# Inverse deviation of y's channel normalisation: one power of 128x512 on GpSimd in place of ScalarE's root and VectorE's reciprocal

## The chip, the cores and the metric

The kernel runs on the 8 cores of one Trainium2 chip. Each core computes one sequence of the batch, and the cores exchange nothing. The metric is the device time of one execution in microseconds (us), that of the slowest core; lower is better.

## The reference

x has 8 sequences of 4096 positions and 1024 channels. One layer is computed, then a final RMSNorm. The branch that the change touches is the first of the two:

```python
def layernorm(x, g, b):
    x32 = x.astype(jnp.float32)
    mu = jnp.mean(x32, axis=-1, keepdims=True)
    xc = x32 - mu
    var = jnp.mean(xc * xc, axis=-1, keepdims=True)
    return (xc * lax.rsqrt(var + EPS)).astype(x.dtype) * g + b

def conformer_conv_branch(val, glu, z, conv_w, conv_b, ln_g, ln_b, w_out):
    a = val * jax.nn.sigmoid(glu)
    y = ... causal depthwise convolution of a, width 31 ... + conv_b
    y = jax.nn.silu(layernorm(y, ln_g, ln_b))
    y = y * jax.nn.silu(z)
    return y @ w_out
```

With h = RMSNorm(x) * (1 + scale) + shift, one projection h @ W_in of 8192 columns gives val, glu, z of branch A, u, v, z of branch B, and the two merge gates. Branch B is GELU(u) times a causal 128x128 position mixing of LayerNorm(GELU(v)), times SiLU(z). Then sigmoid(gA) * yA + sigmoid(gB) * yB goes through W_o, is gated, and is added to x.

## The kernel before

All engines run programs that are written out by hand, with semaphores between them; no scheduler moves anything. Each engine works through its own list in order, and a wait at the head of the list holds everything behind it.

The work of a core has three stages. The first (tiles i = 0 to 7 of 512 positions each) makes h and the gated input of the convolution. The second (64 steps) makes v, the convolution y and the mixing. The third, which is where the change lies, runs again over 8 tiles of 512 positions. In it TensorE computes jobs. A job is a group of 8 matmuls of 128x128 by 128x512 that accumulate into one of 8 PSUM banks; jobs take the banks in turn, and a job starts only when the bank of the job 8 before it has been read out (`take`, `freed_by`). The jobs of a tile, from `pe_order`:

- zb (8 jobs, with the 8 out jobs of the tile before in their midst), u (8), then za.
- After the first za (tiles 1 to 7; after the third in tile 0) the two stat jobs. They sum, over the 1024 channels, y and y squared with a matrix of ones, each value split in a high and a low bf16 part, and leave the sums for the 512 positions, the same on all 128 partitions.
- The rest of za (7 jobs, 5 in tile 0), then gb and yb in turn (16 jobs), then ga and ya in turn (16 jobs). ya needs the whole normalised y.

Between stat and ya lies the normalisation. VectorE makes the mean (L885, into meanB), its square (L888, msqB), the variance (L892, rstdB) and the variance plus EPS (L896, rstdB). ScalarE takes the root (L614, from rstdB to msqB). VectorE takes the reciprocal (L899, from msqB to rstdB). Then, for each of the 8 blocks j of 128 channels, GpSimd subtracts the mean (L1052, into one of two buffers t32a), VectorE multiplies by rstdB (L906, into one of two buffers t32b), ScalarE applies scale, bias and SiLU (L621, into ys), and VectorE multiplies with the SiLU gate (L911, for the last block L915).

ScalarE's list matters for TensorE. Per j it has the read-out of za j (L618), then L621 of block j, and only after all 8 of these pairs the read-outs of gb (L626). So za j + 1 keeps its bank until block j has been multiplied by rstdB. The bank of za 1 is the one that the first yb job takes, that of za 2 goes to the second gb job, and so on, up to the bank of gb 0, which the fifth gb job takes.

GpSimd's list in this stage is, per tile, 7 sums of squares (L1045), some powers of 128x1 for the residual rows (L950, `rstd`, the exponent is the column neghalf that holds -0.5), and the 8 subtractions of the mean, which begin after semaphore dve_ln has reached 5 * i + 5, that is, after the reciprocal. t32a shares its memory with sq (the squares), and t32b with hilo (the bf16 parts that the stat jobs read).

Of the kernel before, what the change touches and what calls it, by code (L numbers as in the profile page):

```python
# [8 lines left out]
ALU = mybir.AluOpType  # L9
AF = mybir.ActivationFunctionType  # L10
# [6 lines left out]
T = 512  # L17
# [5 lines left out]
SEMS = ("ld_const", "ld_wst", "ld_bs", "ld_bgate", "ld_gfin", "ld_y",  # L23
        "pe_row", "act_row", "pool_cast", "pe_mod", "pe_tr", "pe_gate", "pe_val", "pe_v", "pe_conv", "pe_mix", "pe_zb", "pe_u", "pe_stat",
        "pe_za", "pe_gb", "pe_yb", "pe_ga", "pe_ya", "pe_out",
        "act_xn", "act_vn", "act_hT", "act_sg", "act_v", "act_conv", "act_zb", "act_u", "act_sq", "act_hi", "act_sqrt",
        "act_za", "act_ysilu", "act_gb", "act_ga", "act_fin", "pool_fin",
        "dve_init", "dve_ada", "dve_mod", "dve_hT", "dve_stat", "dve_xn", "dve_aT", "dve_wsm", "dve_cb",
        "dve_gacc", "dve_gate", "dve_wo", "dve_vn", "dve_mix", "dve_sz", "dve_su", "dve_s1", "dve_lo",
# [102 lines left out]
def freed_by(job):  # L132

    kind, i, n = job
    if kind == "mod":
        return MOD_FREE[n]
    if kind == "row":
        return ("act_row", n + 1)
    if kind == "tr":
        return h_ready(i, n)  # L140
    if kind == "conv":
        return ("act_conv", 16 * i + 2 * n + 2)
    if kind == "stat":
        return ("dve_ln", 5 * i + 1 + 2 * n)
    name = {"gate": "act_sg", "val": "dve_aT", "v": "act_v", "mix": "dve_mix", "zb": "act_zb", "u": "act_u",
            "za": "act_za", "gb": "act_gb", "yb": "dve_ms", "ga": "act_ga", "ya": "dve_mb",
            "out": "dve_res"}[kind]
    return (name, 8 * i + n + 1)

def build_nc():
# [22 lines left out]
    with ExitStack() as stk:  # L174
        sem = {n: stk.enter_context(nc.semaphore(n)) for n in SEMS}
# [45 lines left out]
        rstdB = at("rstdB", Z + 34 * KB, [128, T], F32)  # L221
        msqB = at("msqB", Z + 36 * KB, [128, T], F32)
# [15 lines left out]
        neghalf, a_col, shift_col = small[:, 0:1], small[:, 8:16], small[:, 16:24]  # L238
# [252 lines left out]
        def scalar_program(act):  # L491
            on = Waits(act)
# [23 lines left out]
            for half in range(2):  # L516
                on.wait_ge("pe_row", half + 1)
                act.activation(out=srow[0:1, half * 512:(half + 1) * 512], in_=bank("row", 0, half)[0:1, :],
                               func=AF.Copy).then_inc(sem["act_row"], 1)
# [24 lines left out]
            for g in range(8):  # L544
                for t in range(8):
                    u = t // 2
                    if g == 0 and t == 0:
# [4 lines left out]
                                   in_=bank("v", g, t)[:, :], func=AF.Gelu).then_inc(sem["act_v"], 1)  # L552
# [42 lines left out]
            for i in range(NT):  # L595
                for j in range(8):
                    if j < 4:
                        on.wait_ge(*(("dve_mb", 8 * (i - 1) + j + 5) if i > 0 else ("dve_aT", 61 + j)))
                    else:
                        on.wait_ge("dve_sz", 8 * i + j - 3)  # L600
                    on.wait_ge("pe_zb", 8 * i + j + 1)
                    act.activation(out=sg[j % 4][:, :], in_=bank("zb", i, j)[:, :],  # L602
                                   func=AF.Silu).then_inc(sem["act_zb"], 1)
                    squares(i, j)
                for j in range(8):
                    on.wait_ge(*(("dve_su", 8 * i + j - 3) if j >= 4 else ("dve_sz", 8 * i + j + 5)))
                    on.wait_ge("pe_u", 8 * i + j + 1)
                    act.activation(out=sg[j % 4][:, :], in_=bank("u", i, j)[:, :],
                                   func=AF.Gelu).then_inc(sem["act_u"], 1)
                    squares(i, 8 + j)  # L610
                    if j == (7 if i == 0 else 5):
                        high_parts(i)
                on.wait_ge("dve_ln", 5 * i + 4)
                act.activation(out=msqB[:, :], in_=rstdB[:, :], func=AF.Sqrt).then_inc(sem["act_sqrt"], 1)  # L614
                for j in range(8):
                    on.wait_ge(*(("dve_ys", 8 * i + j - 3) if j >= 4 else ("dve_su", 8 * i + j + 5)))
                    on.wait_ge("pe_za", 8 * i + j + 1)
                    act.activation(out=phases(sg[j % 4][:, :]), in_=by_phase(bank("za", i, j)[:, :]),  # L618
                                   func=AF.Silu).then_inc(sem["act_za"], 1)
                    on.wait_ge("dve_lnmul", 8 * i + j + 1)  # L620
                    act.activation(out=ys[:, j, :], in_=t32b[j % 2][:, :], func=AF.Silu,  # L621
                                   bias=col(C_CLB, j), scale=col(C_CLG, j)).then_inc(sem["act_ysilu"], 1)
                for j in range(8):
                    on.wait_ge(*(("dve_ms", 8 * i + j - 3) if j >= 4 else ("dve_ys", 8 * i + j + 5)))
                    on.wait_ge("pe_gb", 8 * i + j + 1)
                    act.activation(out=phases(sg[j % 4][:, :]), in_=by_phase(bank("gb", i, j)[:, :]),  # L626
                                   func=AF.Sigmoid).then_inc(sem["act_gb"], 1)
                for j in range(8):
                    on.wait_ge(*(("dve_mb", 8 * i + j - 3) if j >= 4 else ("dve_ms", 8 * i + j + 5)))
                    on.wait_ge("pe_ga", 8 * i + j + 1)  # L630
                    act.activation(out=phases(sg[j % 4][:, :]), in_=by_phase(bank("ga", i, j)[:, :]),  # L631
                                   func=AF.Sigmoid).then_inc(sem["act_ga"], 1)
# [6 lines left out]
        def vector_program(dve):  # L639
            on = Waits(dve)  # L640
# [98 lines left out]
            for kc in range(4, 8):  # L739
# [4 lines left out]
                              op=ALU.add).then_inc(sem["dve_mod"], 1)  # L744
            dve.tensor_tensor(out=a_col[:, :], in0=bmod[:, 16:32:2], in1=cols[:, C_BSC * 8:C_BSC * 8 + 8],
                              op=ALU.add).then_inc(sem["dve_stat"], 1)
# [3 lines left out]
                                     in1=cols[:, C_GPRE * 8:C_GPRE * 8 + 8], op0=ALU.add,  # L750
# [7 lines left out]
            for i in range(NT):  # L758
                if i == 1:
                    on.wait_ge("ld_wst", 32)  # L760
                    dve.tensor_tensor(out=wsTm[:, :, :], in0=wst_f.ap().rearrange("p (h t) -> p h t", h=8),
                                      in1=maskT[:, :].unsqueeze(1).to_broadcast([128, 8, 128]),
                                      op=ALU.mult).then_inc(sem["dve_wsm"], 1)
# [100 lines left out]
            for i in range(NT):  # L864
# [9 lines left out]
                for j in range(8):  # L874
# [6 lines left out]
                    if j == (7 if i == 0 else 6):  # L881
# [2 lines left out]
                on.wait_ge("pool_sub", 8 * i)  # L884
                dve.tensor_scalar(out=meanB[:, :], in0=bank("stat", i, 0)[:, :], scalar1=1.0 / D, scalar2=None,  # L885
                                  op0=ALU.mult).then_inc(sem["dve_ln"], 1)
                on.wait_ge("dve_ln", 5 * i + 1)
                dve.tensor_tensor(out=msqB[:, :], in0=meanB[:, :], in1=meanB[:, :],  # L888
                                  op=ALU.mult).then_inc(sem["dve_ln"], 1)
                on.wait_ge("dve_ln", 5 * i + 2)  # L890
                on.wait_ge("pe_stat", 2 * i + 2)
                dve.scalar_tensor_tensor(out=rstdB[:, :], in0=bank("stat", i, 1)[:, :], scalar=1.0 / D,  # L892
                                         in1=msqB[:, :], op0=ALU.mult,
                                         op1=ALU.subtract).then_inc(sem["dve_ln"], 1)
                on.wait_ge("dve_ln", 5 * i + 3)
                dve.tensor_scalar(out=rstdB[:, :], in0=rstdB[:, :], scalar1=0.0, scalar2=EPS, op0=ALU.max,  # L896
                                  op1=ALU.add).then_inc(sem["dve_ln"], 1)
                on.wait_ge("act_sqrt", i + 1)
                dve.reciprocal(out=rstdB[:, :], in_=msqB[:, :]).then_inc(sem["dve_ln"], 1)  # L899
                on.wait_ge("dve_ln", 5 * i + 5)  # L900
                for j in range(8):
                    on.wait_ge("pool_sub", 8 * i + j + 1)
                    if j < 2:
                        on.wait_ge("pe_stat", 2 * i + 2)
                    on.wait_ge("act_ysilu", 8 * i + j - 1)
                    dve.tensor_tensor(out=t32b[j % 2][:, :], in0=t32a[j % 2][:, :], in1=rstdB[:, :],  # L906
                                      op=ALU.mult).then_inc(sem["dve_lnmul"], 1)
                    if j > 0:
                        on.wait_ge("act_ysilu", 8 * i + j)
                        on.wait_ge("act_za", 8 * i + j)  # L910
                        dve.tensor_tensor(out=ys[:, j - 1, :], in0=ys[:, j - 1, :], in1=sg[(j - 1) % 4][:, :],  # L911
                                          op=ALU.mult).then_inc(sem["dve_ys"], 1)
# [29 lines left out]
        def gpsimd_program(pool):  # L942
            on = Waits(pool)
# [94 lines left out]
            for i in range(NT):  # L1038
                for j in range(1, 8):
                    if i > 0 and j in (3, 5, 7):  # L1040
                        rstd((j - 3) // 2, 5)
                    on.wait_ge("act_sq", 8 * i + j + 1)
                    if j > 1:
                        on.wait_ge("pool_s2", 7 * i + j - 1)
                    pool.tensor_tensor(out=S2[:, :], in0=S2[:, :], in1=sq[j % 2][:, :],  # L1045
                                       op=ALU.add).then_inc(sem["pool_s2"], 1)
                if i > 0:
                    rstd(3, 5)
                for j in range(8):
                    on.wait_ge("dve_ln", 5 * i + 5)  # L1050
                    on.wait_ge("dve_lnmul", 8 * i + j - 1)
                    pool.tensor_tensor(out=t32a[j % 2][:, :], in0=ys[:, j, :], in1=meanB[:, :],  # L1052
                                       op=ALU.subtract).then_inc(sem["pool_sub"], 1)
# [280 lines left out]
```

## Time and profile before

| what | us |
|---|---|
| median of 3 runs (1415.11 to 1582.53) | 1415.87 |
| the profiled execution, its own time | 1411.49 |
| its span on the slowest core (1395.7 to 1409.9 over the 8 cores) | 1409.9 |
| TensorE busy with matmuls in that span | 1346.3 (95%) |
| VectorE busy | 775.8 (55%) |
| ScalarE busy | 570.4 (40%) |
| GpSimd busy | 352.0 (25%) |

The profile describes one execution, on its slowest core (core 3). Its own time is 1.6 us more than its span, from the first to the last instruction, and the mean granted TensorE clock on that core was 0.984 of full speed. PE is TensorE's matmuls, PEld its weight loads, DVE is VectorE, ACT is ScalarE, POOL is GpSimd, SPq the DMA issues of SyncE. Idle time is put down to the instruction that ended it.

### The profile page before, as it was taken

How to read it: one execution, taken by the hardware profiler on the slowest of the kernel's cores; microseconds unless marked ns; L12 is line 12 of the kernel's file. 1: busy time of each engine (PE TensorE's matmuls, PEld its weight loads, DVE VectorE, ACT ScalarE, POOL GpSimd, SP SyncE). 2: the span in 40 equal slices, each digit the busy share in tenths (PEclk: the TensorE clock that was granted, in tenths of full speed). 3: DMA queues.
4: the chain of work that ended last, by engine and by line, in shares of the span. 5: the costliest groups of instructions: out<-in, count | busy, mean ns of one | idle time of the engine just before them, and what ended most of it. 6: DMA issues, size and time to landing. Idle time of an engine off the chain costs nothing.

```text
span 1409.9 us, 21071 instructions; the slowest of 8 cores (1395.7 to 1409.9 us)
## 1 busy us (share of the span) xinstructions
PE 1346.3 (95%) x6630; PEld 643.6 (46%) x6630; DVE 775.8 (55%) x1294; ACT 570.4 (40%) x895; POOL 352.0 (25%) x321
## 2 busy tenths in 40 slices
PE   4999999999999978999999999999999999999996
PEld 1445545545655533444444444444444444444442
DVE  5357544424555556277368357448538638726735
ACT  0345434436777535135134324424423523513520
POOL 0413100007666222032032013112203203203202
PEclk9999999999999989999999999999999999999998
DMA  9989988536778873376457358357456447636652
GB/s 295 321 277 191 192 166 187 141 100 153 145 162 166 166 246 119 123 242 219 163 193 255 145 198 266 138 209 249 147 192 238 160 162 237 226 122 236 212 186 83
DMA packets 109404, 268.99 MB, mean 191 GB/s; under 512 B 6000, under 2 KB 73968, under 8 KB 91888
## 3 DMA queue, kind: packets, MB, share of 16 engines
q1 hardware_dynamic: 75760, 242.48, 50.8%
q0 software_dynamic: 16640, 16.78, 10.3%
q10 hardware_dynamic: 16896, 8.39, 2.1%
q8 instruction: 56, 0.92, 0.3%
q14 instruction: 52, 0.43, 0.1%
HBM read 248.75 MB, written 50.33 MB: 212 GB/s over the span
## 4 chain that ended last, share of the span: by engine, by line
PE 74%; DMA 9%; DVE 8%; issue 4%; ACT 2%; POOL 2%; SPq 0%; DVEq 0%; POOLq 0%; ACTq 0%
PE ps L313 41%; PE ps L320 8%; PE ps L345 7%; PE ps L432 6%; PE ps L480 5%; DMA sb_R<-scr_a 3%; DVE sb_t32b L906 3%; DMA scr_a<-sb_aTs 2%; PE ps L442 2%; PE ps L390 2%; PE ps L305 2%; DMA sb_ada<-w_ada 2%; DVE sb_rstdB L899 2%; POOL sb_t32a L1052 2%; DMA sb_wb<-scr_w 1%
## 5 line engine op out<-in xcount | busy, mean ns | idle before, releaser
L313 PE MATMUL ps<-sb_hT,sb_wb 128*128 128x512 bf16 x2560 | 580.5, 381 | 17.7 <-DMA sb_wb<-scr_w 9.1
L313 PEld LDWEIGHTS ps<-sb_hT,sb_wb 128*128 128x128 bf16 x2560 | 250.4, 98 | 325.1 <-issue 28.7
L313 PE MATMUL ps<-sb_hT,sb_glu_all 128*128 128x512 bf16 x896 | 199.8, 381 | 0.3 <-ACT sb_hT L497 0.3
L1045 POOL TENSOR_TENSOR sb_S<-sb_S,sb_sq 128x512 f32<-128x512 f32 x56 | 73.9, 1319 | 469.3 <-ACT sb_sq L591 466.1
L950 POOL TENSOR_TENSOR sb_small<-sb_small 128x1 f32<-128x1 f32 x96 | 67.2, 700 | 350.4 <-DVE sb_small L658 245.6
L313 PEld LDWEIGHTS ps<-sb_hT,sb_glu_all 128*128 128x128 bf16 x896 | 88.0, 98 | 102.0 <-issue 3.2
L1052 POOL TENSOR_TENSOR sb_t32a<-sb_ys,sb_meanB 128x512 f32<-128x512 bf16 x64 | 79.3, 1249 | 197.6 <-DVE sb_rstdB L899 169.9
L928 DVE TENSOR_TENSOR sb_mbt<-ps,sb_sg 128x512 bf16<-128x512 f32 x64 | 44.3, 692 | 142.5 <-PE ps L320 142.5
L432 PE MATMUL ps<-sb_wb,sb_hT 128*128 128x512 bf16 x512 | 121.0, 379 | 0.0
L480 PE MATMUL ps<-sb_s,sb_wb 128*128 128x512 bf16 x512 | 120.9, 379 | 0.0
L320 PE MATMUL ps<-sb_ys,sb_wb 128*128 128x512 bf16 x512 | 120.9, 379 | 0.0
L345 PE MATMUL ps<-sb_wb,sb_ms 128*128 128x512 bf16 x512 | 111.8, 379 | 1.6 <-DVE sb_ms L932 1.6
L631 ACT ACTIVATE sb_sg<-ps 128x512 bf16<-128x512 f32 x64 | 38.2, 597 | 182.8 <-PE ps L313 182.8
L729 DVE TENSOR_TENSOR sb_aTs<-ps,sb_sg 128x512 bf16<-128x512 f32 x60 | 40.5, 689 | 111.7 <-PE ps L313 84.2
L906 DVE TENSOR_TENSOR sb_t32b<-sb_t32a,sb_rstdB 128x512 f32<-128x512 f32 x64 | 88.6, 1395 | 11.7 <-POOL sb_t32a L1052 11.7
L922 DVE TENSOR_TENSOR sb_ms<-ps,sb_sg 128x512 bf16<-128x512 f32 x64 | 42.1, 688 | 91.2 <-PE ps L480 79.4
L977 POOL TENSOR_TENSOR sb_toep<-sb_cst,sb_taps 128x1536 bf16<-128x1536 f32 x32 | 90.7, 2838 | 0.1
L817 DVE TENSOR_TENSOR sb_s<-sb_s,sb_sg 128x512 bf16<-128x512 bf16 x128 | 54.3, 451 | 52.4 <-ACT sb_sg L602 41.4
L345 PEld LDWEIGHTS ps<-sb_wb,sb_ms 128*128 128x128 bf16 x512 | 50.1, 98 | 62.3 <-issue 2.1
L621 ACT ACTIVATE sb_ys<-sb_t32b,sb_cols 128x512 bf16<-128x512 f32 x64 | 51.9, 810 | 64.8 <-DVE sb_t32b L906 64.8
L320 PEld LDWEIGHTS ps<-sb_ys,sb_wb 128*128 128x128 bf16 x512 | 50.1, 98 | 60.4
L480 PEld LDWEIGHTS ps<-sb_s,sb_wb 128*128 128x128 bf16 x512 | 50.0, 98 | 60.5 <-issue 0.3
(102 smaller groups left out, 1413.6 us busy)
## 6 DMA issues: line engine op xcount, KB each, us to landing
sb_wb<-scr_w SPq DMA_DIRECT2D x128, 1024.0 KB, 6.7
sb_xn<-x SPq DMA_DIRECT2D x32, 512.0 KB, 17.6
sb_xf<-x SPq DMA_DIRECT2D x32, 512.0 KB, 9.8
out<-sb_xf SPq DMA_DIRECT2D x32, 512.0 KB, 3.7
scr_w<-w_in POOLq DMA_DIRECT2D x10, 1024.0 KB, 22.1
sb_ada<-w_ada SPq DMA_DIRECT2D x8, 1024.0 KB, 19.9
scr_a<-sb_aTs SPq DMA_DIRECT2D x16, 512.0 KB, 12.5
sb_R<-scr_a SPq DMA_DIRECT2D x16, 512.0 KB, 6.5
```

What stands on the lines that cost most here:

```text
L313: last = pe.matmul(b[:, :], w[:, kc, (n % 4) * 128:(n % 4) * 128 + 128], h_strip(i, kc), start=(kc == 0), stop=(kc == 7))
L320: last = pe.matmul(b[:, :], w[:, kc, (n % 4) * 128:(n % 4) * 128 + 128], rhs[:, kc, :], start=(kc == 0), stop=(kc == 7))
L345: last = pe.matmul(b[:, :], ms[:, kc, u * 128:(u + 1) * 128], w[:, kc, :], start=(kc == 0), stop=(kc == 7))
L432: last = pe.matmul(b[:, :], hT[:, kc, c, :], vw[t % 2][:, kc, :], start=(kc == 0), stop=(kc == 7))
L480: last = pe.matmul(b[:, :], w[:, kc, (j % 4) * 128:(j % 4) * 128 + 128], s_strip(i, kc), start=(kc == 0), stop=(kc == 7))
L621: act.activation(out=ys[:, j, :], in_=t32b[j % 2][:, :], func=AF.Silu, bias=col(C_CLB, j), scale=col(C_CLG, j)).then_inc(sem["act_ysilu"], 1)
L817: dve.tensor_tensor(out=s_strip(i, j), in0=s_strip(i, j), in1=chunks(sg[j % 4][:, :]), op=ALU.mult).then_inc(sem[name], 1)
L906: dve.tensor_tensor(out=t32b[j % 2][:, :], in0=t32a[j % 2][:, :], in1=rstdB[:, :], op=ALU.mult).then_inc(sem["dve_lnmul"], 1)
L950: pool.tensor_tensor(out=rstd1[k][:, :], in0=tmp1[k][:, :], in1=neghalf[:, 0:1], op=ALU.pow).then_inc(sem["pool_rstd"], 1)
L977: pool.tensor_tensor(out=toep[k][:, sl, :, :], in0=E8.unsqueeze(1).unsqueeze(3).to_broadcast([128, 12, 8, 16]), in1=taps[j % 2][:, 12 * q: ...
L1045: pool.tensor_tensor(out=S2[:, :], in0=S2[:, :], in1=sq[j % 2][:, :], op=ALU.add).then_inc(sem["pool_s2"], 1)
L1052: pool.tensor_tensor(out=t32a[j % 2][:, :], in0=ys[:, j, :], in1=meanB[:, :], op=ALU.subtract).then_inc(sem["pool_sub"], 1)
```

## The change

ScalarE's root and VectorE's reciprocal are left out, and with them the semaphore act_sqrt. GpSimd raises rstdB to the power -0.5 in place, as one TENSOR_TENSOR of 128x512 float32 whose second input is the 128x1 column neghalf, read 512 times over. It counts up a new semaphore pool_pow, and VectorE's multiplications wait for it. The first subtraction of the mean stands ahead of the power and no longer waits for the whole of VectorE's chain: it waits for the mean, and, because of the shared memory, for the low parts (dve_lo) and the stat jobs. The counting of dve_ln goes from 5 to 4 in a tile.

```diff
-        return ("dve_ln", 5 * i + 1 + 2 * n)
+        return ("dve_ln", 4 * i + 1 + 2 * n)
...
-                on.wait_ge("dve_ln", 5 * i + 4)
-                act.activation(out=msqB[:, :], in_=rstdB[:, :], func=AF.Sqrt).then_inc(sem["act_sqrt"], 1)
...
                 dve.tensor_scalar(out=rstdB[:, :], in0=rstdB[:, :], scalar1=0.0, scalar2=EPS, op0=ALU.max,
                                   op1=ALU.add).then_inc(sem["dve_ln"], 1)
-                on.wait_ge("act_sqrt", i + 1)
-                dve.reciprocal(out=rstdB[:, :], in_=msqB[:, :]).then_inc(sem["dve_ln"], 1)
-                on.wait_ge("dve_ln", 5 * i + 5)
                 for j in range(8):
                     on.wait_ge("pool_sub", 8 * i + j + 1)
+                    on.wait_ge("pool_pow", i + 1)
...
                 for j in range(8):
-                    on.wait_ge("dve_ln", 5 * i + 5)
+                    on.wait_ge("dve_ln", 4 * i + 1)
+                    if j < 2:
+                        on.wait_ge("dve_lo", 2 * i + 2)
+                        on.wait_ge("pe_stat", 2 * i + 2)
+                    if j == 1:
+                        on.wait_ge("dve_ln", 4 * i + 4)
+                        pool.tensor_tensor(out=rstdB[:, :], in0=rstdB[:, :], in1=neghalf.to_broadcast([128, T]),
+                                           op=ALU.pow).then_inc(sem["pool_pow"], 1)
                     on.wait_ge("dve_lnmul", 8 * i + j - 1)
                     pool.tensor_tensor(out=t32a[j % 2][:, :], in0=ys[:, j, :], in1=meanB[:, :],
                                        op=ALU.subtract).then_inc(sem["pool_sub"], 1)
```

On GpSimd, in tile 0, the rows from the last sum of squares on stood like this before (117 and 118 are the two buffers t32a):

```order
L1045 TENSOR_TENSOR sb_S_131<-sb_S_131,sb_sq_122 128x512
L1052 TENSOR_TENSOR sb_t32a_117<-sb_ys,sb_meanB 128x512
L1052 TENSOR_TENSOR sb_t32a_118<-sb_ys,sb_meanB 128x512
L1052 TENSOR_TENSOR sb_t32a_117<-sb_ys,sb_meanB 128x512
L1052 TENSOR_TENSOR sb_t32a_118<-sb_ys,sb_meanB 128x512
```

On GpSimd in the changed kernel the same place reads as follows (sb_small holds the column neghalf):

```order
L1041 TENSOR_TENSOR sb_S_131<-sb_S_131,sb_sq_122 128x512
L1055 TENSOR_TENSOR sb_t32a_117<-sb_ys,sb_meanB 128x512
L1052 TENSOR_TENSOR sb_rstdB<-sb_rstdB,sb_small 128x512
L1055 TENSOR_TENSOR sb_t32a_118<-sb_ys,sb_meanB 128x512
L1055 TENSOR_TENSOR sb_t32a_117<-sb_ys,sb_meanB 128x512
```

The power has come in between the first and the second subtraction; everything else on GpSimd keeps its place.

On VectorE, in tile 1, the rows from the mean to the first gate product stood like this before (119 and 120 are the two buffers t32b):

```order
L885 TENSOR_SCALAR sb_meanB<-ps 128x512
L888 TENSOR_TENSOR sb_msqB<-sb_meanB 128x512
L892 SCALAR_TENSOR_TENSOR sb_rstdB<-ps,sb_msqB 128x512
L896 TENSOR_SCALAR sb_rstdB<-sb_rstdB 128x512
L899 RECIPROCAL sb_rstdB<-sb_msqB 128x512
L906 TENSOR_TENSOR sb_t32b_119<-sb_t32a_117,sb_rstdB 128x512
L906 TENSOR_TENSOR sb_t32b_120<-sb_t32a_118,sb_rstdB 128x512
L911 TENSOR_TENSOR sb_ys<-sb_ys,sb_sg_133 128x512
```

On VectorE in the changed kernel the same place reads:

```order
L883 TENSOR_SCALAR sb_meanB<-ps 128x512
L886 TENSOR_TENSOR sb_msqB<-sb_meanB 128x512
L890 SCALAR_TENSOR_TENSOR sb_rstdB<-ps,sb_msqB 128x512
L894 TENSOR_SCALAR sb_rstdB<-sb_rstdB 128x512
L902 TENSOR_TENSOR sb_t32b_119<-sb_t32a_117,sb_rstdB 128x512
L902 TENSOR_TENSOR sb_t32b_120<-sb_t32a_118,sb_rstdB 128x512
L907 TENSOR_TENSOR sb_ys<-sb_ys,sb_sg_133 128x512
```

The reciprocal is gone, and the multiplications stand right behind the variance plus EPS. TensorE's and SyncE's lists are unchanged, and ScalarE's loses the root alone, one in each tile.

## Rows read from the trace of the kernel before

**Rows 1.** The page: the span, and each engine's busy time, share and instructions.
```profile
span 1409.9 us, 21071 instructions; the slowest of 8 cores (1395.7 to 1409.9 us)
PE 1346.3 (95%) x6630; PEld 643.6 (46%) x6630; DVE 775.8 (55%) x1294; ACT 570.4 (40%) x895; POOL 352.0 (25%) x321
```

**Rows 2.** TensorE's waits: line, releaser, total us, times, longest us.
```profile
PE ps L313 <- ACT sb_sg L618: 5.5, 2, 4.0
...
PE ps L313 <- ACT sb_sg L626: 3.2, 7, 0.7
```

**Rows 3.** The chain that ended last, 740 to 830 us: start us, us, what.
```profile
756.63 0.44 DVE sb_rstdB L896
757.27 1.16 issue
758.43 0.64 ACT sb_msqB L614
759.16 3.37 DVE sb_rstdB L899
762.73 1.16 POOL sb_t32a L1052
763.98 1.57 DVE sb_t32b L906
```

**Rows 4.** Timeline of TensorE, tile 3: start us, us, instructions, [idle before, releaser].
```profile
754.33 13.98 PE L313 MATMUL ps<-sb_hT,sb_wb 128*128 128x512 bf16 x64
768.14 1.89 PE L480 MATMUL ps<-sb_s,sb_wb 128*128 128x512 bf16 x8
769.87 1.89 PE L313 MATMUL ps<-sb_hT,sb_wb 128*128 128x512 bf16 x8
...
780.79 1.89 PE L313 MATMUL ps<-sb_hT,sb_wb 128*128 128x512 bf16 x8 [0.40 <-ACT sb_sg L626]
```

**Rows 5.** Timeline of ScalarE, tile 3.
```profile
757.14 1.28 ACT L614 ACT_TABLE_LOAD   x1 [4.58 <-DVE sb_rstdB L896]
...
765.64 0.81 ACT L621 ACTIVATE sb_ys<-sb_t32b,sb_cols 128x512 bf16<-128x512 f32 x1 [4.67 <-DVE sb_t32b L906]
766.36 0.58 ACT L618 ACTIVATE sb_sg<-ps 128x512 bf16<-128x512 f32 x1
```

**Rows 6.** Timeline of VectorE, tile 3.
```profile
754.17 0.69 DVE L885 TENSOR_SCALAR sb_meanB<-ps 128x512 f32<-128x512 f32 x1 [0.55 <-PE ps L470]
754.96 0.69 DVE L888 TENSOR_TENSOR sb_msqB<-sb_meanB 128x512 f32<-128x512 f32 x1
755.83 0.69 DVE L892 SCALAR_TENSOR_TENSOR sb_rstdB<-ps,sb_msqB 128x512 f32<-128x512 f32 x1 [0.18 <-DVE sb_msqB L888]
```

**Rows 7.** Single groups, ns min/median/max, first and last start: GpSimd's powers, scalings, products, sums.
```profile
L950 POOL TENSOR_TENSOR sb_small<-sb_small x96: 542/548/1536, 9.8 to 1404.0; 128x1 f32<-128x1 f32 x96
L1033 POOL TENSOR_SCALAR sb_small<-sb_small x32: 255/264/266, 314.4 to 483.2; 128x1 f32<-128x1 f32 x32
L1058 POOL TENSOR_TENSOR sb_xf<-sb_xf,sb_gfin x2: 2339/2343/2347, 1393.0 to 1397.7; 128x1024 f32<-128x1024 f32 x2
L1045 POOL TENSOR_TENSOR sb_S<-sb_S,sb_sq x56: 1257/1268/2097, 502.9 to 1297.9; 128x512 f32<-128x512 f32 x56
```

**Rows 8.** The same for VectorE's multiplication by rstdB and GpSimd's subtraction.
```profile
L906 DVE TENSOR_TENSOR sb_t32b<-sb_t32a,sb_rstdB x64: 677/1645/1652, 536.6 to 1337.0; 128x512 f32<-128x512 f32 x64
L1052 POOL TENSOR_TENSOR sb_t32a<-sb_ys,sb_meanB x64: 1157/1212/1481, 535.3 to 1335.0; 128x512 f32<-128x512 bf16 x64
```

**Rows 9.** Timeline of TensorE, tile 0.
```profile
533.76 1.89 PE L313 MATMUL ps<-sb_hT,sb_wb 128*128 128x512 bf16 x8 [1.44 <-ACT sb_sg L618]
539.66 5.30 PE L313 MATMUL ps<-sb_hT,sb_wb 128*128 128x512 bf16 x16 [4.01 <-ACT sb_sg L618]
```

**Rows 10.** Windows: stretch, its length, PE busy (matmuls), granted clock, DMA share, GB/s.
```profile
536.00:540.00 4.00, 0.34 (x2) 1.00 0.00 0
540.00:544.00 4.00, 4.00 (x13) 0.57 0.14 16
544.00:548.00 4.00, 4.00 (x20) 1.00 0.62 246
```

More of the change, by code:

```diff
@@ L25 @@
         "pe_za", "pe_gb", "pe_yb", "pe_ga", "pe_ya", "pe_out",
-        "act_xn", "act_vn", "act_hT", "act_sg", "act_v", "act_conv", "act_zb", "act_u", "act_sq", "act_hi", "act_sqrt",
+        "act_xn", "act_vn", "act_hT", "act_sg", "act_v", "act_conv", "act_zb", "act_u", "act_sq", "act_hi", "pool_pow",
         "act_za", "act_ysilu", "act_gb", "act_ga", "act_fin", "pool_fin",
@@ L886, in vector_program @@
                                   op0=ALU.mult).then_inc(sem["dve_ln"], 1)
-                on.wait_ge("dve_ln", 5 * i + 1)
+                on.wait_ge("dve_ln", 4 * i + 1)
                 dve.tensor_tensor(out=msqB[:, :], in0=meanB[:, :], in1=meanB[:, :],
                                   op=ALU.mult).then_inc(sem["dve_ln"], 1)
-                on.wait_ge("dve_ln", 5 * i + 2)
+                on.wait_ge("dve_ln", 4 * i + 2)
                 on.wait_ge("pe_stat", 2 * i + 2)
@@ L894, in vector_program @@
                                          op1=ALU.subtract).then_inc(sem["dve_ln"], 1)
-                on.wait_ge("dve_ln", 5 * i + 3)
+                on.wait_ge("dve_ln", 4 * i + 3)
                 dve.tensor_scalar(out=rstdB[:, :], in0=rstdB[:, :], scalar1=0.0, scalar2=EPS, op0=ALU.max,
                                   op1=ALU.add).then_inc(sem["dve_ln"], 1)
-                on.wait_ge("act_sqrt", i + 1)
-                dve.reciprocal(out=rstdB[:, :], in_=msqB[:, :]).then_inc(sem["dve_ln"], 1)
-                on.wait_ge("dve_ln", 5 * i + 5)
                 for j in range(8):
                     on.wait_ge("pool_sub", 8 * i + j + 1)
+                    on.wait_ge("pool_pow", i + 1)
                     if j < 2:
@@ L1049, in gpsimd_program @@
                 for j in range(8):
-                    on.wait_ge("dve_ln", 5 * i + 5)
+                    on.wait_ge("dve_ln", 4 * i + 1)
+                    if j < 2:
[5 more added lines that the diff above has]
+                                           op=ALU.pow).then_inc(sem["pool_pow"], 1)
                     on.wait_ge("dve_lnmul", 8 * i + j - 1)
```

## The prediction

> **What bounds the kernel now.** I read the page's busy times first: TensorE is busy for 1346.3 of 1409.9 us, the other engines for 55% and less [rows 1]. So an edit on the others counts only where TensorE comes to wait for it. TensorE's waits are next. Two groups belong to the normalisation: 5.5 us for the read-outs of za (all in tile 0) and 3.2 us for those of gb (7 times, at most 0.7 us) [rows 2]. They are small, but they show that the normalisation's chain already ends just after TensorE needs it, in each of the 8 tiles. The chain that ended last goes through it in tile 3: variance plus EPS, an issue gap (ScalarE's table load), root, reciprocal, first subtraction, first multiplication [rows 3]. There is no slack behind which a longer chain could hide.
>
> How far a delay reaches TensorE I read in the timelines of tile 3. Behind the stat jobs TensorE has 64 matmuls, that is 8 jobs (za 1 to 7 and gb 0), from 754.33 to 768.14, 1.73 us a job; then the first yb job starts [rows 4]. It takes the bank of za 1, which ScalarE reads out from 766.36 to 766.94, right behind the first L621 [rows 5]. So there is 1.2 us to spare there. At the end of ScalarE's pairs it is used up: gb 4 starts 0.40 us late [rows 4]. The distance of the two points is ScalarE's pace, set by the loop of subtraction, multiplication and SiLU, which the change leaves alone.
>
> **The change, part by part.**
>
> Removed, on the path: from the end of L896 at 757.06 (756.63 + 0.43) to the first multiplication at 763.98 pass 6.92 us [rows 3]. In it lie the table load of 1.28 us [rows 5], the root, the reciprocal of 3.35 us and the first subtraction of 1.16 us, with small gaps.
>
> Added, on the path: the power, of length P. GpSimd would start it some 0.08 us after L896 ends, as ScalarE's table load did (757.14) [rows 5], and the multiplication would start 0.08 us after it. So the first multiplication comes P + 0.16 after L896 instead of 6.92, a shift of P - 6.76.
>
> Moved: the first subtraction now runs beside VectorE's L888 and L892, since it waits only for the mean, which is there at 754.86 [rows 6]. Both it and L888 would start around 754.95. A VectorE product of two SBUF inputs beside a subtraction of GpSimd takes 1645 ns at the median and 677 ns at best [rows 8], so L888 may lose up to 0.97 us, or nothing if it starts first. I take 0.5 us, about the middle, between 0 and 0.97. The Trainium skill (SBUF — State Buffer, section SBUF: two separate sides) explains such rows by a pair of ports that one instruction holds whole: a VectorE operation with two SBUF inputs and a GpSimd operation that reads SBUF exclude each other. By that rule the power would block VectorE for its whole length too; here nothing of VectorE's could run in it anyway, since its next instruction waits for the power.
>
> So the shift of the chain is P - 6.3 us in a tile. All of it lands on TensorE: at the first yb job the shift less 1.2 us, and at gb 4 the 0.40 us that is missing already plus the shift. After a wait TensorE is slow for a moment as well: after the 4.01 us in tile 0, 16 matmuls took 5.30 us [rows 9], where two jobs at 1.73 us (and 0.16 for the modelled end) are 3.62, a loss of 1.7 us; the granted clock was 0.57 in the 4 us behind, some at the level of 1.2 GHz, and 1.00 from 544 on [rows 10]. This loss lies inside the chain's: shift - 1.2 + 1.7 at yb is the shift + 0.5, against the shift + 0.4 at gb 4. The net change of a tile is therefore the shift to 0.1 us. Tile 0 has its slow stretch already, and there the end of the wait moves by the shift too.
>
> Off the path: 8 reciprocals of VectorE (27 us in all), 8 roots and 8 table loads of ScalarE go, at times when both wait. I count nothing for them. The table load for SiLU at L618 stays, but moves to the first za, where ScalarE is idle. Behind the power on GpSimd stand the other 7 subtractions; the loop after the first multiplication is as before, since before too the second subtraction ran beside the first multiplication. No DMA moves, and SyncE's issues wait for jobs of TensorE, so they shift with it.
>
> How long is P? No 128x512 power is in the trace, so I bound it. GpSimd's float32 products and sums take 2343 ns for 1024 columns and 1268 for 512 [rows 7]: 2.10 ns a column, and 0.19 us fixed. The power of one column takes 548 ns [rows 7], so 0.36 us more than a simple operation of one column would. Lower end: all of that is paid once and columns stream at 2.10 ns: 1.27 + 0.36 = 1.6 us. Upper end: each column pays the 355 ns: 0.19 + 512 x 0.355 = 182 us. The mechanism decides: a power is a long chain of dependent steps, and the ends differ by how many columns GpSimd works on at once. A scaling with two operations on one column takes 264 ns [rows 7], 0.07 more than the fixed part, so an extra simple operation is far cheaper than a power, which speaks for a real amount of work in each column. Near the lower end that work would have to vanish, so I take the middle, on a scale of ratios, between the length that changes nothing (6.3 us) and the upper end (182 us): the root of 6.3 x 182 is 34 us, 66 ns a column, as if 5 columns were under way at once.
>
> **The sum.** 8 tiles x (34 - 6.3) = 221.6 us. The profiled execution took 1411.5 us, so 1633.1 on its basis; the median of the runs shown is 4.4 us above it, and I give the time on the median's: 1637.5 us.
>
> **The rivals.**
>
> *The power streams* (P at its lower end, 1.6 us). For it: the other GpSimd operations do stream. Against it: the 548 ns of the one-column power. The chain would be 4.7 us shorter in each tile, and TensorE's waits of 5.5 and 3.2 us would go, with the 1.7 us of slow clock in tile 0: 10.4 us at most, as beyond that TensorE waits for nothing here. 1415.9 - 10.4 = 1405.5 us, not slower than before. It decides up to P = 9.8 us (19 ns a column): until there 8 x (P - 6.3) stays below 28 us, which is 2% of the time, and about what a measurement of this kernel can tell from no change.
>
> *The columns hardly overlap* (P at its upper end, 182 us). For it: the only row of a power. Against it: that row may hold one-off work, a single column has nothing to overlap with, and GpSimd's simple operations overlap well. 8 x (182 - 6.3) = 1405.6, so 2821 us. TensorE would stand still for 170 us in each tile.
>
> *The delay is partly hidden.* If TensorE had further work that does not need ScalarE, less than the shift would land on it. Against it: the order of the jobs is fixed, and the eight banks are full after gb 0. What could be saved is the 1.2 us at yb at most, 10 us in all: 1628 us with P = 34.
>
> **How the numbers follow.** Forecast, P between 10 and 117 us, and with it the hidden part: 0.68 (0.64 and 0.04). The power streams or nearly (P under 10): 0.18. P above 117, up to no overlap: 0.14. The predicted time is that of the forecast. A range that leaves at most 2 in 10 out has to take in the streaming case, 1405, and may end above at P = 117: 1415.9 + 8 x 110.7 = 2301. The likeliest case's own range is 1445 to 2301. Slower by over 2%: 0.82 by these cases. Within 2%: 0.17. Faster by over 2%: 0.01, as only 10.4 us can be won and 28 would be needed.
>
> **What would show it.** In the changed kernel's profile: eight GpSimd TENSOR_TENSOR of 128x512 writing sb_rstdB, each of length P, starting within 0.2 us of VectorE's variance plus EPS; one subtraction ahead of each; VectorE's first multiplication waiting for GpSimd some P per tile; TensorE's waits for ScalarE's L618 read-outs 8 times P - 7.5 or so, at the first yb job of tiles 1 to 7; granted clock near 0.5 for 3 to 4 us behind each; no L614 table load. Wrong would be: P under 10 us; a TensorE loss that isn't 8 times P - 6.3 within a microsecond a tile; a slow stretch behind each wait that is far longer than tile 0's, which would add to the sum; a first VectorE square longer than 1.7 us.

## The result

The changed kernel takes 2020.62 us in its profiled execution and 2031.9 us in the median of 4 runs, against 1411.49 us and a median of 1415.87 us before. The ratio is 1.4328, with a 95% interval of 1.4125 to 1.4531. In some executions the cores of one die run longer at a lower granted clock, whatever the kernel (2120.74 us for the changed kernel, 1582.53 for the one before), and every ratio in this document leaves such executions out. It is slower by 609 us, profile against profile. The forecast was slower by 222 us, so the direction was right and the size was not.

The page of the changed kernel's profile answers to [rows 1]. Its chain of what ended last now has one instruction of GpSimd at the top:

```profile
span 2019.1 us, 21063 instructions; the slowest of 8 cores (2006.5 to 2019.1 us)
PE 1362.4 (67%) x6630; PEld 648.7 (32%) x6630; DVE 749.3 (37%) x1286; ACT 555.2 (27%) x879; POOL 1010.6 (50%) x329
...
POOL sb_rstdB L1052 32%; PE ps L313 26%; PE ps L480 6%; PE ps L320 5%; PE ps L432 5%; PE ps L345 4%; DMA scr_a<-sb_aTs 3%; PE ps L442 2%; DMA sb_R<-scr_a 1%; DMA sb_wb<-scr_w 1%; DMA sb_ada<-w_ada 1%; DMA sb_gateb<-b_gate_row 1%; DMA sb_gt_f<-w_ada 1%; PE ps L305 1%; DVE sb_t32b L902 1%
```

The single group of the power on the changed kernel's core 5 (ns min/median/max, first and last start) gives the length that was unknown, 81.94 us in all eight tiles:

```profile
L1052 POOL TENSOR_TENSOR sb_rstdB<-sb_rstdB,sb_small x8: 81938/81938/81962, 533.7 to 1850.8; 128x512 f32<-128x512 f32 x8
```

TensorE's waits in the changed kernel answer to [rows 2]. Before, it waited 8.7 us for ScalarE in this stage, now 599.7 us, all for the read-outs of za (L616 there). The sums are the same on each of the eight cores, to 0.1 us. In tiles 1 to 7 the waiting instruction is the first yb job (L480), in tile 0 a job of L313:

```profile
PE ps L480 <- ACT sb_sg L616: 518.7, 7, 74.4
PE ps L313 <- ACT sb_sg L616: 81.0, 1, 81.0
```

One tile in the changed kernel's timelines shows the chain step by step; the rows answer to [rows 4 to 6]. GpSimd, VectorE, ScalarE and TensorE follow one another, each in a piece of its own:

```profile
1097.69 1.48 POOL L1055 TENSOR_TENSOR sb_t32a<-sb_ys,sb_meanB 128x512 f32<-128x512 bf16 x1 [14.64 <-DVE sb_meanB L883]
1099.71 81.94 POOL L1052 TENSOR_TENSOR sb_rstdB<-sb_rstdB,sb_small 128x512 f32<-128x512 f32 x1 [0.54 <-DVE sb_rstdB L894]
1181.62 1.16 POOL L1055 TENSOR_TENSOR sb_t32a<-sb_ys,sb_meanB 128x512 f32<-128x512 bf16 x1
```
```profile
1097.47 0.69 DVE L886 TENSOR_TENSOR sb_msqB<-sb_meanB 128x512 f32<-128x512 f32 x1
...
1099.14 0.43 DVE L894 TENSOR_SCALAR sb_rstdB<-sb_rstdB 128x512 f32<-128x512 f32 x1
...
1181.75 2.17 DVE L902 TENSOR_TENSOR sb_t32b<-sb_t32a,sb_rstdB 128x512 f32<-128x512 f32 x2 [82.19 <-POOL sb_rstdB L1052]
```
```profile
1183.42 0.81 ACT L619 ACTIVATE sb_ys<-sb_t32b,sb_cols 128x512 bf16<-128x512 f32 x1 [85.31 <-DVE sb_t32b L902]
1184.13 0.58 ACT L616 ACTIVATE sb_sg<-ps 128x512 bf16<-128x512 f32 x1
```
```profile
1096.83 13.98 PE L313 MATMUL ps<-sb_hT,sb_wb 128*128 128x512 bf16 x64
1184.86 3.57 PE L480 MATMUL ps<-sb_s,sb_wb 128*128 128x512 bf16 x8 [74.05 <-ACT sb_sg L616]
1188.22 2.35 PE L313 MATMUL ps<-sb_hT,sb_wb 128*128 128x512 bf16 x8
1190.41 1.89 PE L480 MATMUL ps<-sb_s,sb_wb 128*128 128x512 bf16 x8
```

From the end of variance plus EPS (1099.57) to the first multiplication (1181.75) now pass 82.18 us in place of 6.92. The shift is 75.26 us, 602 us in eight tiles. TensorE does its eight jobs, as before, and then stands still until ScalarE has read out za 1. The first job after that takes almost twice its time. The windows of the same stretch (columns as in [rows 10]) show the clock at the level of 1.2 GHz, while TensorE is idle and for some 4 us after:

```profile
1181.00:1185.00 4.00, 0.14 (x1) 0.50 0.00 0
1185.00:1189.00 4.00, 4.00 (x10) 0.50 0.00 0
1189.00:1193.00 4.00, 4.00 (x19) 0.98 0.01 2
```

So the 609.2 us between the two spans divide into 591.0 us more waiting for ScalarE (599.7 - 8.7) and 16.1 us more of TensorE's own time (1362.4 - 1346.3). Of these, 15.1 us are slow restarts: in each of tiles 1 to 7 the first two jobs take 3.57 and 2.35 us in place of 1.89 each, which is 2.14 us more, and in tile 0 16 matmuls take 5.42 us in place of 5.30 [rows 9]. The last 1.0 us lies elsewhere (the two profiles are also of different cores, 5 and 3). The 2 us left are TensorE's other waits, 44.5 us in all here and 42.6 before.

### The profile page after: what moved, and what is told of

Its sections match the earlier page's. It is cut to its first block, busy times and chain, and to the rows that moved or that the text cites. A ratio compares the mean times of both kernels' runs of the same rounds, so it can differ in the third digit from the quotient of the medians.

```text
span 2019.1 us, 21063 instructions; the slowest of 8 cores (2006.5 to 2019.1 us)
## 1 busy us (share of the span) xinstructions
PE 1362.4 (67%) x6630; PEld 648.7 (32%) x6630; DVE 749.3 (37%) x1286; ACT 555.2 (27%) x879; POOL 1010.6 (50%) x329
## 4 chain that ended last, share of the span: by engine, by line
PE 50%; POOL 33%; DMA 9%; DVE 4%; issue 2%; SPq 1%; ACT 1%; DVEq 0%; POOLq 0%; ACTq 0%
POOL sb_rstdB L1052 32%; PE ps L313 26%; PE ps L480 6%; PE ps L320 5%; PE ps L432 5%; PE ps L345 4%; DMA scr_a<-sb_aTs 3%; PE ps L442 2%; DMA sb_R<-scr_a 1%; DMA sb_wb<-scr_w 1%; DMA sb_ada<-w_ada 1%; DMA sb_gateb<-b_gate_row 1%; DMA sb_gt_f<-w_ada 1%; PE ps L305 1%; DVE sb_t32b L902 1%
## 5 line engine op out<-in xcount | busy, mean ns | idle before, releaser
L1052 POOL TENSOR_TENSOR sb_rstdB<-sb_rstdB,sb_small 128x512 f32<-128x512 f32 x8 | 655.5, 81941 | 4.6 <-DVE sb_rstdB L894 4.6
L313 PE MATMUL ps<-sb_hT,sb_wb 128*128 128x512 bf16 x2560 | 582.7, 382 | 91.1 <-ACT sb_sg L616 81.0
L480 PE MATMUL ps<-sb_s,sb_wb 128*128 128x512 bf16 x512 | 132.6, 406 | 518.7 <-ACT sb_sg L616 518.7
L313 PEld LDWEIGHTS ps<-sb_hT,sb_wb 128*128 128x128 bf16 x2560 | 252.1, 99 | 400.4 <-issue 105.2
L480 PEld LDWEIGHTS ps<-sb_s,sb_wb 128*128 128x128 bf16 x512 | 51.8, 102 | 587.4 <-issue 533.6
L313 PE MATMUL ps<-sb_hT,sb_glu_all 128*128 128x512 bf16 x896 | 199.1, 380 | 0.3 <-ACT sb_hT L497 0.3
L313 PEld LDWEIGHTS ps<-sb_hT,sb_glu_all 128*128 128x128 bf16 x896 | 87.9, 98 | 101.8 <-issue 2.9
```

The costliest lines, as they stand in the source:

```text
L313: last = pe.matmul(b[:, :], w[:, kc, (n % 4) * 128:(n % 4) * 128 + 128], h_strip(i, kc), start=(kc == 0), stop=(kc == 7))
L480: last = pe.matmul(b[:, :], w[:, kc, (j % 4) * 128:(j % 4) * 128 + 128], s_strip(i, kc), start=(kc == 0), stop=(kc == 7))
L1052: pool.tensor_tensor(out=rstdB[:, :], in0=rstdB[:, :], in1=neghalf.to_broadcast([128, T]), op=ALU.pow).then_inc(sem["pool_pow"], 1)
```

## The experiments

All were made from one of the two kernels by the edit that is shown. Times are set against the kernel before on the same chip where a ratio stands.

**How the power's length grows with its columns (widths).**

```diff
+                        n = (1, 2, 4, 16, 64, 128, 256, 384)[i]
-                        pool.tensor_tensor(out=rstdB[:, :], in0=rstdB[:, :], in1=neghalf.to_broadcast([128, T]),
+                        pool.tensor_tensor(out=rstdB[:, 0:n], in0=rstdB[:, 0:n], in1=neghalf.to_broadcast([128, n]),
```

> The changed kernel with the power taken over the first 1, 2, 4, 16, 64, 128, 256 and 384 columns in tiles 0 to 7; the other columns keep variance plus EPS, so the normalisation is left out for them. Theory A (every column pays the same): the line through 0.55 us for 1 column and 81.94 us for 512 is 0.39 us + 0.1593 us a column, so 0.55, 0.71, 1.03, 2.9, 10.6, 20.8, 41.2 and 61.6 us. Rival B (few columns pay the 0.36 us of the one-column row each, and columns overlap only in a long instruction): 4 columns near 1.6 us, 16 near 5.9, 64 near 23, bending to 81.9 at 512. Time: the last four tiles shift the chain by P - 6.7 us, 107 us in all, the first four gain the waits of before (about 9 us): some 1514 us by A.

The groups of GpSimd in that kernel, different shapes apart (busy us, mean ns | idle before):

```profile
L1053 POOL TENSOR_TENSOR sb_rstdB<-sb_rstdB,sb_small 128x384 f32<-128x384 f32 x1 | 61.5, 61538 | 0.5 <-DVE sb_rstdB L894 0.5
L1053 POOL TENSOR_TENSOR sb_rstdB<-sb_rstdB,sb_small 128x256 f32<-128x256 f32 x1 | 41.1, 41138 | 0.5 <-DVE sb_rstdB L894 0.5
...
L1053 POOL TENSOR_TENSOR sb_rstdB<-sb_rstdB,sb_small 128x64 f32<-128x64 f32 x1 | 10.5, 10532 | 0.9 <-DVE sb_rstdB L894 0.9
L1053 POOL TENSOR_TENSOR sb_rstdB<-sb_rstdB,sb_small 128x16 f32<-128x16 f32 x1 | 2.9, 2907 | 0.5 <-DVE sb_rstdB L894 0.5
L1053 POOL TENSOR_TENSOR sb_rstdB<-sb_rstdB,sb_small 128x4 f32<-128x4 f32 x1 | 1.0, 1015 | 0.5 <-DVE sb_rstdB L894 0.5
L1053 POOL TENSOR_TENSOR sb_rstdB<-sb_rstdB,sb_small 128x2 f32<-128x2 f32 x1 | 0.7, 703 | 0.5 <-DVE sb_rstdB L894 0.5
L1053 POOL TENSOR_TENSOR sb_rstdB<-sb_rstdB,sb_small 128x1 f32<-128x1 f32 x1 | 0.6, 559 | 0.5 <-DVE sb_rstdB L894 0.5
```

Theory A holds from end to end, to 0.1 us. Between 256 and 384 columns a column costs (61538 - 41138) / 128 = 159.4 ns, between 4 and 16 it costs 157.7, between 16 and 64 it costs 158.9. The second column alone adds 144 ns (703 - 559). The fixed part is 41.14 - 256 x 0.1594 = 0.33 us, and 0.40 for one column (0.56 - 0.16). The time was 1526.15 us in one run, 12 us above the expected 1514; in that execution the slowest core waited 15.6 us for the DMAs of the convolution's input (7.3 before), so most of the rest lies outside this stage.

**Does the length hang on the numbers or on the partitions? (forms)** In place of the power stood, tile by tile:

```diff
+  tile 0: in0=ones32[:, 0:1].to_broadcast([128, T]), in1=neghalf, pow        (base 1)
+  tile 1: rstdB[0:64, :], pow        tile 5: rstdB[0:16, :], pow
+  tile 2: four pow of 128 columns    tile 3: in1=rstdB[:, :], pow
+  tile 4: in1=ones32[:, 0:1].to_broadcast([128, T]), pow                     (exponent 1)
+  tile 6: op=ALU.mult                tile 7: unchanged
```

> The changed kernel with another instruction in place of the power in each tile, so the normalisation isn't the reference's: base 1 in all columns; 64 partitions only; four instructions of 128 columns; the exponent a whole tensor that varies; exponent 1; 16 partitions only; a product in place of the power; the power as it is. Theory A (a fixed amount of work for each column, whatever the numbers and however many partitions): 81.9 us each for the tensors of 512 columns, also with base 1, exponent 1, a varying exponent, 64 and 16 partitions; four of 128 columns 83 in sum; the product 1.27. Rival B (the length hangs on the numbers or on how many partitions take part): base 1 and exponent 1 well under 82 us, 64 partitions 41, 16 partitions 10.

GpSimd's timeline in that kernel, the rows of tiles 0, 1, 2, 3, 4, 5 and 6:

```profile
531.01 81.96 POOL L1053 TENSOR_TENSOR sb_rstdB<-sb_ones,sb_small 128x512 f32<-128x512 f32 x1 [0.52 <-DVE sb_rstdB L894]
722.09 81.93 POOL L1056 TENSOR_TENSOR sb_rstdB<-sb_rstdB,sb_small 64x512 f32<-64x512 f32 x1 [0.53 <-DVE sb_rstdB L894]
909.80 82.80 POOL L1061 TENSOR_TENSOR sb_rstdB<-sb_rstdB,sb_small 128x128 f32<-128x128 f32 x4 [0.53 <-DVE sb_rstdB L894]
1097.89 81.94 POOL L1066 TENSOR_TENSOR sb_rstdB<-sb_rstdB 128x512 f32<-128x512 f32 x1 [0.53 <-DVE sb_rstdB L894]
1285.71 81.94 POOL L1069 TENSOR_TENSOR sb_rstdB<-sb_rstdB,sb_ones 128x512 f32<-128x512 f32 x1 [0.88 <-DVE sb_rstdB L894]
1473.63 81.93 POOL L1072 TENSOR_TENSOR sb_rstdB<-sb_rstdB,sb_small 16x512 f32<-16x512 f32 x1 [0.53 <-DVE sb_rstdB L894]
1660.96 1.04 POOL L1076 TENSOR_TENSOR sb_rstdB<-sb_rstdB,sb_small 128x512 f32<-128x512 f32 x1 [0.52 <-DVE sb_rstdB L894]
```

Neither the numbers nor the partitions matter: 16 partitions cost as much as 128. In tile 0 the power is not in place either, and in tile 3 no input is read over and over. The same shape with a product takes 1.04 us, a 79th. Rival B is out. (The product was expected at 1.27 us, the time of a sum of two full tensors [rows 7]. Here one input is a single column read over and over; that this is what makes it shorter is not shown.) The profiled execution took 1942.70 us, with the loss of seven powers in place of eight.

**Half of the power (half).**

```diff
+                        pool.tensor_tensor(out=rstdB[:, 0:256], in0=rstdB[:, 0:256],
+                                           in1=neghalf.to_broadcast([128, 256]),
```

> The changed kernel with the power over 256 of the 512 columns in every tile; the other columns keep variance plus EPS. Theory A (P is linear in columns and lands on TensorE whole): P = 41.2 us, shift 41.2 - 6.7 = 34.5 us a tile, 276 us, and about 7 us for TensorE's slow restarts as in the changed kernel: 1694 us, ratio 1.20. Rival B (part of the loss of the changed kernel is the slow clock or something else that does not shrink with P): the loss falls by less than 8 x 40.7 = 326 us from the changed kernel's 2020.6, so a time over 1705.

Measured: 1707.71 us in the median, ratio 1.2071 (1.1847 to 1.2296), with eight powers of 41.14 us. The profiled execution took 1705.29 us, on B's line by a hair; its cores span 1679.6 to 1703.7 us, and the slowest, core 0, waited 15.5 us for the DMAs of the convolution's input, where the changed kernel's waited 4.2. TensorE's waits for ScalarE, which leave that out, decide:

```profile
PE ps L480 <- ACT sb_sg L616: 233.1, 7, 33.6
PE ps L313 <- ACT sb_sg L616: 40.2, 1, 40.2
```

Together 273.3 us, 326.4 less than the 599.7 of the whole power, and 8 x (81.94 - 41.14) = 326.4. What is taken off the power comes off TensorE's wait to a tenth of a microsecond. Theory A.

**A product in the power's place (mult).**

```diff
-                                           op=ALU.pow).then_inc(sem["pool_pow"], 1)
+                                           op=ALU.mult).then_inc(sem["pool_pow"], 1)
```

> The changed kernel with a product in place of the power, all else as it is; the inverse deviation is left out. Theory A (the place of the instruction and its waits cost nothing, only its length): a product of 128x512 takes 1.27 us, the chain is 5.4 us shorter than before in each tile, TensorE's waits of 5.5 and 3.2 us and the slow clock in tile 0 go: 1401 to 1405 us, ratio 0.993 to 0.996. Rival B (the hand-over to GpSimd and back, or the subtraction moved beside VectorE's square, costs as well): some of TensorE's 8.7 us of waits stay, 1410 us or more.

The profiled execution took 1400.12 us, the ratio is 0.9955 (0.9888 to 1.0023). By its interval the time alone doesn't tell A from B; the waits do: no wait for ScalarE's read-outs of za or gb is left in TensorE's list, on any core. VectorE's first multiplication shows why, 1.29 us after its last instruction in place of 6.9:

```profile
748.92 0.43 DVE L894 TENSOR_SCALAR sb_rstdB<-sb_rstdB 128x512 f32<-128x512 f32 x1
750.64 2.16 DVE L902 TENSOR_TENSOR sb_t32b<-sb_t32a,sb_rstdB 128x512 f32<-128x512 f32 x2 [1.29 <-POOL sb_rstdB L1052]
```

So the place, the waits and the moved subtraction cost TensorE nothing. Had the power streamed, the 8.7 us of waits would have gone, and with the 1.7 us of slow clock in tile 0 that is the 10.4 us of the first rival. The ratio, 6 us faster with an interval from 16 us faster to 3 us slower, has room for it but doesn't show it.

**Can part of the delay be hidden? (zalead_pow, zalead)** ScalarE reads out za 0 to 3 ahead of its first SiLU of y, and then stays ahead; once in the changed kernel, once in the one before.

```diff
-                for j in range(8):
-                    on.wait_ge(*(("dve_ys", 8 * i + j - 3) if j >= 4 else ("dve_su", 8 * i + j + 5)))
...
+                for j in range(8):
+                    for z in (range(4) if j == 0 else (j + 3,) if j < 5 else ()):
+                        on.wait_ge(*(("dve_ys", 8 * i + z - 3) if z >= 4 else ("dve_su", 8 * i + z + 5)))
```

> The changed kernel with the same lead of four for ScalarE's read-outs of za. Theory A (the fifth gb job binds): TensorE runs three jobs more ahead of the power's end, but waits for the read-out of gb 0 after it; the loss of 82 us a tile falls by 0.5 to 1 us: 2012 to 2017 us. Rival B (the banks of za bind): three jobs of 1.73 us a tile are hidden, 8 x 5.2 = 41 us faster than the changed kernel: about 1979 us.

> The kernel before with ScalarE's read-outs of za running four blocks ahead of its SiLU of y, so that three more banks are free while TensorE waits for the normalisation. Theory A (what binds is the fifth gb job, whose bank is read out only after all eight SiLUs of y): the 3.2 us of waits in tiles 1 to 7 stay, tile 0 keeps about 3.8 of its 5.5 us: 0 to 3 us faster. Rival B (what binds are the banks of za at the first yb jobs): the waits go in all tiles, 8 us or more faster.

With the power, TensorE's waits and its timeline behind the power (the first wait stands at the third gb job, the second at the fifth) read:

```profile
PE ps L313 <- ACT sb_sg L617: 564.9, 8, 73.6
PE ps L313 <- ACT sb_sg L625: 27.7, 8, 3.9
```
```profile
1194.44 3.57 PE L313 MATMUL ps<-sb_hT,sb_wb 128*128 128x512 bf16 x8 [70.13 <-ACT sb_sg L617]
...
1207.62 1.89 PE L313 MATMUL ps<-sb_hT,sb_wb 128*128 128x512 bf16 x8 [3.91 <-ACT sb_sg L625]
```

Three jobs did move ahead of the wait, which fell by 34.8 us in all. But 27.7 us came back at the fifth gb job, whose bank is read out only behind the eight SiLUs of y. The sum is 592.6 us, 7.1 less than the 599.7 of the changed kernel; Theory A expected 4 to 8 less. The time, 2034.56 us in the profile with a ratio of 1.4385 (1.4312 to 1.4459), met neither expectation in absolute numbers. It was measured beside runs of the kernel before from 1416.75 us up, and its ratio can't be told from the changed kernel's. Without the power (zalead) the waits are 1.4 us for za and 7.8 us for gb on every core, 9.2 in place of 8.7. Tile 0 has 3.9 of them, as A expected (3.8). In tiles 1 to 7, where A expected the 3.2 us to stay, the fifth gb job now waits 5.3 us, 0.7 in place of 0.4 in most tiles. The ratio is 1.0056 (1.0005 to 1.0107): no gain, but not A's 0 to 3 us faster either. Why a loss of some 8 us comes with 0.5 us more waiting stays open.

**The moved subtraction alone, in the kernel before (earlysubs).**

```diff
-                    on.wait_ge("dve_ln", 5 * i + 5)
+                    on.wait_ge("dve_ln", 5 * i + 1)
+                    if j < 2:
+                        on.wait_ge("dve_lo", 2 * i + 2)
+                        on.wait_ge("pe_stat", 2 * i + 2)
```

> The kernel before with one part of the change alone: the first two subtractions of the mean wait for the mean, the low parts and the stat jobs, not for the reciprocal; root and reciprocal stay. Theory A (the chain's end decides): the first multiplication comes 1.4 us sooner and takes 0.68 in place of 1.65 us, as no subtraction runs beside it, so the chain is some 2.3 us shorter; the 3.2 us of waits on the read-outs of gb go and the 5.5 of tile 0 fall to about 3: 5 to 6 us faster, 1406 us, ratio 0.996. Rival B (the subtraction beside VectorE's square delays it by 0.97 us, and the loop just starts earlier and waits later): no gain, waits of 8 us or more stay.

VectorE's timeline in that kernel, answering to [rows 3, 6]:

```profile
763.41 0.69 DVE L888 TENSOR_TENSOR sb_msqB<-sb_meanB 128x512 f32<-128x512 f32 x1
...
765.08 0.43 DVE L896 TENSOR_SCALAR sb_rstdB<-sb_rstdB 128x512 f32<-128x512 f32 x1
767.61 3.35 DVE L899 RECIPROCAL sb_rstdB<-sb_msqB 128x512 f32<-128x512 f32 x1 [2.10 <-ACT sb_msqB L614]
771.13 1.29 DVE L906 TENSOR_TENSOR sb_t32b<-sb_t32a,sb_rstdB 128x512 f32<-128x512 f32 x2 [0.17 <-DVE sb_rstdB L899]
```

The square keeps its 0.69 us with a subtraction beside it. The first multiplication comes 5.62 us after variance plus EPS (765.51 to 771.13) in place of 6.92, and two take 1.29 us in place of 2.17. TensorE's waits fell from 8.7 to 3.4 us on every core, all in tile 0:

```profile
PE ps L313 <- ACT sb_sg L618: 3.4, 2, 1.9
```

That is the mechanism of A, yet the ratio is 1.0002 (0.9955 to 1.0048). The 5.3 us of waits are 0.4% of this kernel, less than that interval can show. The slow restart of tile 0 is gone as well (16 matmuls take 3.61 us there), and with its 1.7 us the gain should be 0.5%, at the interval's very end: the traces show the mechanism, the time doesn't show the gain.

**The two together (both).** Both edits, in the kernel before.

> The kernel before with the early subtractions and the lead of four together. Theory A: the chain is 2.3 us shorter, which is more than tiles 1 to 7 lack; tile 0 lacks 3.8 - 2.3 = 1.5 us: 7 to 9 us faster than before, 1403 us, ratio 0.994. Rival B (the two don't add, or the lead makes ScalarE late for VectorE): not faster than the early subtractions alone.

The waits fell to 1.8 us on every core:

```profile
PE ps L313 <- ACT sb_sg L619: 1.4, 1, 1.4
...
PE ps L313 <- ACT sb_sg L627: 0.4, 1, 0.4
```

The ratio is 0.9909 (0.9864 to 0.9954). Of the versions that compute the whole layer this is the only one that is faster than the kernel before with an interval that leaves out 1, by about 13 us, where 7 to 9 were expected and lie inside the interval. The waits that went, 6.9 us, and the slow restart of tile 0, 1.7 us, make 8.6; what the rest is, if it is real, no run shows. Root and reciprocal stay where they were.

**Undoing the move in the changed kernel (subbehind), and moving both (subsahead).**

```diff
-                    if j == 1:
+                    if j == 0:        (subbehind)
+                    if j == 2:        (subsahead)
                         on.wait_ge("dve_ln", 4 * i + 4)
```

> The changed kernel with one part undone: the power stands ahead of the first subtraction, not behind it. Theory A (the moved subtraction took its own 1.16 us out of the chain and cost VectorE nothing): the first multiplication starts 83.3 us after variance plus EPS in place of 82.18, and TensorE's waits for the read-outs of za grow by 8 x 1.15 = 9 us from 599.7 to about 609. Rival B (the subtraction beside VectorE's square was paid for in the chain): VectorE's square or the power's start comes sooner by up to 0.9 us, and the waits stay within 2 us of 599.7.

> The changed kernel with both first subtractions ahead of the power. Theory A (a VectorE product beside a subtraction of GpSimd is slow only while they overlap): the power starts about 0.75 us later, as two subtractions take 2.9 us, but the first multiplication takes 0.68 in place of 1.65 us and the second follows at once: TensorE's waits for za stay at 599.7 within 3 us. Rival B (VectorE's square, which now has a subtraction beside it and behind it, is delayed): waits over 605.

With the power first, TensorE waited 526.5 + 82.1 = 608.6 us for za, with both subtractions first 518.2 + 80.9 = 599.1 us. Both are Theory A's numbers, 609 and 599.7. In the second the power began at 552.11, 0.98 us after variance plus EPS, and the quicker first multiplication gave that back. Their times, 2046.74 and 2038.38 us in one run each, include 18 us of waits for the convolution's DMAs and are no measure of the edit.

## Why the prediction was wrong

**What bounds the kernel** was right: the chain from the stat jobs to the read-outs had next to no slack, and the whole delay landed on TensorE (half, zalead_pow).

**The step that failed is the length of the power**, the term P in the sum: 34 us forecast, 81.94 measured. Both bounds that the rows gave, 1.6 and 182 us, were true bounds, but the value in between rested on no row. It was the middle, on a scale of ratios, between 182 and 6.3 us, and 6.3 is the length of what the power replaced, which says nothing of the power; the lower bound of 1.6 would have given 17. The middle supposed that about five columns are under way at once. The row of the one-column power gave 0.36 us beyond a simple operation. The widths divide it into 0.16 us that every column pays, and some 0.2 us that are paid once. The overlap of columns that was to shorten a long power isn't there: the second column already adds 144 ns, and none behind it costs less. Which steps GpSimd takes within a column no run shows. The rival of columns that hardly overlap supposed that all 0.36 are paid by every column, which was out by a factor of 2.2; the forecast was out by 2.4 on the other side.

The estimate of 46 us by the Trainium skill's four independent chains (GPSIMD Engine Reference, section Performance pitfalls for Q7 kernels) was too short too. The measured line decides: 159.4 ns a column.

**The sum**, with the measured length put in, is 1411.5 + 8 x (81.94 - 6.3) = 2016.6 us, 4 us under the profiled 2020.6. Its small terms:

- The power started 0.14 us after variance plus EPS, not 0.08.
- The subtraction beside VectorE's square cost VectorE nothing (692 ns in earlysubs, 0.69 in the changed kernel), where I had charged 0.5 us. It was the subtraction that grew, from 1.16 to 1.48 us, off the path; VectorE's square had started 0.22 us ahead of it. By the Trainium skill (SBUF — State Buffer, section SBUF: two separate sides) the one that starts first holds the shared ports for its whole length and the other is blocked. The trace agrees as to which of the two is held; the subtraction grew by 0.32 us where the two overlap for 0.47.
- The slow restart cost 2.14 us in each of tiles 1 to 7, where I had read 1.7 from tile 0. At the first yb job a tile so loses the shift - 1.2 + 2.1, half a us more than the shift + 0.4 at gb 4 that I had counted.

The first two terms took 0.4 us off the shift that the forecast would have given with this P (75.26 measured, 75.64 by P - 6.3), and the third added 0.5 us. That they nearly cancel, so that the sum comes out within 4 us, is luck.

**The rivals.** That the power streams fell with the first row of the trace, but what it would have given to TensorE's waits was right (mult). That the delay is partly hidden fell with the changed kernel itself: the 1.2 us to spare were there (74.05 us of waiting for a shift of 75.26), but the slow restart of 2.14 us used them up. Nor did it help in zalead_pow to free the banks for three more jobs.

**Range and chances.** The time lies in the range, 1405 to 2301 us, which was wide because the bounds of P were, and P in the forecast's own stretch, 10 to 117 us. The forecast size of the loss was 2.7 times too small.

## What to carry to other kernels

A one-column row of an operation prices its fixed part and its first column together; here it bounded the long form from above, and the simple operations bounded it from below, but the middle was a guess. Where the bounds lie a hundred times apart, two widths of the operation, timed in any kernel, settle more than the rest of the profile. An operation that suits a column of statistics (96 powers of 128x1 at 0.55 us here) must not be carried over to 512 columns by its name: 512 x 0.16 us is thirteen times the 6.3 us that it replaced. Look too at what stands beside the heavy edit: the early subtractions, a side remark of this diff, were the only part of it that helped, and only in sum with a second small edit could the clock show it.

## What the runs showed of the hardware

- GpSimd's power costs 159.4 ns a column plus 0.33 to 0.40 us, from 1 to 512 columns; 512 columns cost the same for 16, 64 or 128 partitions, for base 1, exponent 1 or an exponent that varies. A product of the same shape takes 1.04 us.
- As all 128 partitions here hold the same 512 sums, the 81.94 us do the same work 128 times. The 512 values laid out as 128x4 would take 1.015 us (widths), but they would then have to be spread over the partitions again; that wasn't tried.
- A wait twenty times as long hardly made TensorE's restart slower. In tile 0, 16 matmuls took 5.42 us after a wait of 81.0 us, and 5.30 after one of 4.01 [rows 9]. After 74 us, in the tiles behind, the first job took 3.57 us, the second 2.35, the third its usual 1.89.
